# Second dense half: gate and up by seven products of 2x2 blocks, tokens in two halves

### What is the reference?

```python
D_MODEL = 1024
D_FF = 2816
DEEP_ALPHA = (2 * DEPTH) ** 0.25

def swiglu(x, w_gate, w_up, w_down):
    return (jax.nn.silu(x @ w_gate) * (x @ w_up)) @ w_down

def ffn_half_step(x, w_gate, w_up, w_down, g, b):
    return layer_norm(DEEP_ALPHA * x + 0.5 * swiglu(x, w_gate, w_up, w_down), g, b)
```

### What does the change do?

A new `ffn_seven` takes the place of `ffn` in the second dense half. It takes two blocks of hidden features at a time as a 2x2 problem: the weights' halves by inner dimension and by block, the activations' halves by inner dimension and by two quarters of the tokens (272 each). Seven products of combined operands and sums of the products give the four results of the 2x2 problem. The tokens are worked in two halves of 544, so each weight is loaded, combined and split twice. The first half's variances, transposes, scaling and stores are placed in blocks 12 to 15 of the 22, inside the second half's loop. The loop is unrolled. The old low and high buffers of the mixer's output are kept under plain and split names so that both types can use the memory.

```diff
+TOKS = NT // 2
+QT = NT // 4
+PARTS = 2
+PAIRS = FB // 2
+ORDER = (0, 3, 1, 2, 4, 5, 6)
+X_ORDER = ORDER
+BANK_OF = (0, 1, 2, 0, 1, 2, 3)
...
+            def pair(kind, j):
...
+                sp.wait_ge(wlo_done[kind], 7 * j)
+                w = w_gate if kind == "g" else w_up
+                sp.dma_start(view[kind], w[0, :, bass.ts(c, 2 * P)].rearrange("(k p) f -> p k f", p=P)
+                             ).then_inc(raw_in[kind], 16)
...
+        @block.gpsimd
+        def _(pool):
+            def mix(kind, j, n):
...
+                if n == 0:
+                    ins = pool.tensor_tensor(w_view(w_mixed, 2), a21, a22, ALU.add)
+                elif n == 1:
+                    ins = pool.tensor_tensor(w_sum[:, :].rearrange("p (k f) -> p k f", k=4),
+                                             w_view(w_mixed, 2), a11, ALU.subtract)
+                elif n == 2:
+                    ins = pool.tensor_tensor(w_view(w_mixed, 4), a11, a21, ALU.subtract)
+                else:
+                    ins = pool.tensor_tensor(w_view(w_mixed, 5), a12,
+                                             w_sum[:, :].rearrange("p (k f) -> p k f", k=4), ALU.subtract)
+                ins.then_inc(mixed[kind], 1)
...
+            def phase(kind, j):
+                nxt, jn = other[kind], j + (kind == "u")
+                mix(nxt, jn, 0)
+                mix(nxt, jn, 1)
+                fourth(kind, j)
+                mix(nxt, jn, 2)
+                cross(kind, j)
+                mix(nxt, jn, 3)
...
+        @block.tensor
+        def _(pe):
+            def product(kind, j, i):
+                grp = j // PAIRS
+                bank = ps[:, base[kind] + BANK_OF[i], 0:QT]
+                pe.wait_ge(wlo_done[kind], 7 * j + PLACE[i] + 1)
+                if j % PAIRS == 0 and kind == "g":
+                    pe.wait_ge(s["x_made"], 7 * grp + X_PLACE[i] + 1)
+                n_down = 8 * max(j - 1, 0)
+                if i in (0, 1, 2, 6) and j >= 1:
+                    pe.wait_ge(summed[kind], 5 * j - {0: 3, 1: 2, 2: 1, 6: 0}[i])
+                if n_down and i in (0, 2):
+                    pe.wait_ge(s["added"], n_down - 3 + (i == 2) + 2 * (kind == "u"))
+                if i == 3:
+                    pe.wait_ge(copied[kind], 2 * j + 1)
+                if i == 4:
+                    pe.wait_ge(summed[kind], 5 * j + 1)
+                if i == 5:
+                    pe.wait_ge(copied[kind], 2 * j + 2)
+                for k in range(4):
+                    for p, (w, x) in enumerate(((w_hi, xf_hi), (w_hi, xf_lo), (w_lo, xf_hi))):
+                        last = pe.matmul(bank, w[:, i, k * P:(k + 1) * P], x[:, i, k, :],
+                                         start=k == 0 and p == 0, stop=k == 3 and p == 2)
+                last.then_inc(filled[kind], 1)
...
+            def down(d):
+                grp, par = d // PAIRS, d % 2
+                pe.wait_ge(s["dlo_made"], 2 * d + 2)
+                pe.wait_ge(s["hlo"], d + 1)
...
+                for m in range(KT):
...
+                    if 8 * d + m - 3 > 0:
+                        pe.wait_ge(s["added"], 8 * d + m - 3)
+                    for t in range(2):
+                        for k in range(2):
+                            for p, (w, x) in enumerate(((wide[0], h_hi), (wide[0], h_lo), (wide[1], h_hi))):
+                                last = pe.matmul(ps[:, 2 * (m % 4) + t, 0:QT], w[:, k, m * P:(m + 1) * P],
+                                                 x[:, par, 2 * k + t, :], start=k == 0 and p == 0,
+                                                 stop=k == 1 and p == 2)
...
+            for j in range(last_j + 1):
+                gates(j)
+                if j >= 1:
+                    down(j - 1)
+            down(last_j)
...
+        @block.scalar
+        def _(act):
+            def high(kind, j, i):
...
+                if jb >= 0:
+                    act.wait_ge(filled[before], 7 * jb + i + 1)
+                act.activation(w_view(w_hi, i), src, ACT.Copy).then_inc(whi_done[kind], 1)
...
+            def phase(kind, j):
...
+                act.activation(first_p, ps[:, b, 0:QT], ACT.Copy).then_inc(copied[kind], 1)
+                high(nxt, jn, 0)
...
+                act.activation(third_p, ps[:, b + 2, 0:QT], ACT.Copy).then_inc(copied[kind], 1)
+                for i in (3, 1, 2):
+                    high(nxt, jn, i)
+                if j >= 1:
+                    down_high(2 * j - 2 + (kind == "u"))
+                for i in (4, 5, 6):
+                    high(nxt, jn, i)
...
+        @block.vector
+        def _(dve):
+            def phase(kind, j):
...
+                low(nxt, jn, 0)
...
+                dve.tensor_tensor(sum_u[:, :], first_p, ps[:, b + 1, 0:QT], ALU.add).then_inc(summed[kind], 1)
+                low(nxt, jn, 3)
...
+                dve.tensor_tensor(gate[:, 0, :] if kind == "g" else first_p, first_p, ps[:, b, 0:QT], ALU.add
+                                  ).then_inc(summed[kind], 1)
+                low(nxt, jn, 1)
+                low(nxt, jn, 2)
...
+                dve.tensor_tensor(sum_v, sum_u[:, :], ps[:, b + 1, 0:QT], ALU.add).then_inc(summed[kind], 1)
+                if j >= 1:
+                    down_low(2 * j - 2 + (kind == "u"))
+                low(nxt, jn, 4)
...
+            low("g", 0, 0)
+            for k in range(4):
+                scale(0, k)
+            low_x(0, 0)
+            for k in range(4, KT):
+                scale(0, k)
+            low("g", 0, 3)
+            low("g", 0, 1)
+            dve.wait_ge(s["shifted_in"], KT)
+            t1, t2 = x_mixed[:, 2], x_mixed[:, 1]
+            dve.tensor_tensor(t1, res[:, 0:4, QT:2 * QT], res[:, 0:4, 0:QT], ALU.subtract).then_inc(s["x_mixed"], 1)
+            dve.wait_ge(s["x_mixed"], 1)
+            dve.tensor_tensor(t2, res[:, 4:8, QT:2 * QT], t1, ALU.subtract).then_inc(s["x_mixed"], 1)
+            for i in X_ORDER[1:4]:
+                low_x(0, i)
...
             with nc.cleanup_on_exit():
-                ffn(nc, "ffn2", a["ffn2_w_gate"], a["ffn2_w_up"], a["ffn2_w_down"], res, mix_hi, mix_lo,
-                    raws, ident, ones_mean, rstd_tok, weigh=True,
-                    store=(a["ln3_g"][0], a["ln3_b"], out["y_prompt"], out["y_sample"]),
-                    fresh=Fresh(gb, shift[:, 0, :], rows, rstd))
+                ffn_seven(nc, "ffn2", a["ffn2_w_gate"], a["ffn2_w_up"], a["ffn2_w_down"], res, mix_hi, mix_lo,
+                          mix_hi_plain, mix_lo_plain, raws, ident, ones_mean, Fresh(gb, shift[:, 0, :], rows, rstd),
+                          (a["ln3_g"][0], a["ln3_b"], out["y_prompt"], out["y_sample"]))
```

More of the change, by code:

```diff
@@ L65, in sem, with twin @@
         return self.nc.alloc_semaphore(f"{self.name}_{name}")
+def twin(sc, name, shape):
+    with ExitStack() as brief:
+        plain = Scope(sc.nc, brief, sc.name, side=sc.side).sb(f"{name}_plain", shape)
+    return plain, sc.sb(name, shape, F32R)
 class Named(dict):
@@ L775, in _, with first_pair @@
                 per_chunk(dve, gates, down, centre_all, lambda: down_lo(0))
+TOKS = NT // 2
[3 more added lines that the diff above has]
+ORDER = (0, 3, 1, 2, 4, 5, 6)
+PLACE = {i: n for n, i in enumerate(ORDER)}
+X_ORDER = ORDER
+X_PLACE = PLACE
+BANK_OF = (0, 1, 2, 0, 1, 2, 3)
+OUT_TILES = (((0, P), (P, P), (2 * P, P), (3 * P, P), (4 * P, TOKS - 4 * P)),
+             ((TOKS, P), (TOKS + P, P), (TOKS + 2 * P, P), (TOKS + 3 * P, PROMPT - TOKS - 3 * P), (PROMPT, SAMPLE)))
+def first_pair(sc, name):
+    return {k: sc.sb(f"{name}_raw_{k}", [P, 2 * D]) for k in "gu"}
@@ L3561, in decoder_step @@
                     m = Scope(nc, ctx, "mixer")
-                    mix_hi = m.sb("mix_hi", [P, KT, TP], F32R)
-                    mix_lo = m.sb("mix_lo", [P, KT, TP], F32R)
+                    mix_hi_plain, mix_hi = twin(m, "mix_hi", [P, KT, TP])
+                    mix_lo_plain, mix_lo = twin(m, "mix_lo", [P, KT, TP])
                     q = Scope(nc, c3, "att").sb("q", [P, 4, NT])
@@ L3576, in decoder_step @@
             res = Scope(nc, c2, "second").sb("res", [P, KT, TP])
-            raws = first_weights(Scope(nc, c2, "second"), "ffn2")
+            raws = first_pair(Scope(nc, c2, "second"), "ffn2")
             rstd_tok = Scope(nc, c2, "second").sb("rstd_tok", [P, TILES])
@@ L3583, in decoder_step @@
                              gb, a["ln2_g"], a["ln2_b"],
-                             lambda eng, sem: load_first(eng, raws, a["ffn2_w_gate"], a["ffn2_w_up"], sem), rows)
+                             lambda eng, sem: load_first_pair(eng, raws, a["ffn2_w_gate"], a["ffn2_w_up"], sem), rows)
             with nc.cleanup_on_exit():
-                ffn(nc, "ffn2", a["ffn2_w_gate"], a["ffn2_w_up"], a["ffn2_w_down"], res, mix_hi, mix_lo,
-                    raws, ident, ones_mean, rstd_tok, weigh=True,
-                    store=(a["ln3_g"][0], a["ln3_b"], out["y_prompt"], out["y_sample"]),
-                    fresh=Fresh(gb, shift[:, 0, :], rows, rstd))
```

(3 more changed lines are left out.)

656 lines of the change are left out of this document (added).

### What did one profiled run look like?

How to read it: one execution, slowest core, us unless ns; L and a number is a source line. 1 busy time by engine, 2 the same in 40 slices (tenths; PEclk the granted TensorE clock), 3 DMA queues, 4 the chain that set the end, 5 groups by cost and what they waited for, 6 DMA issues and landing times. The chain is left out here.

```text
span 3019.0 us, 44482 instructions
## 1 busy us (share of the span) xinstructions
PE 2785.3 (92%) x17300; PEld 2557.1 (85%) x17300; DVE 1537.9 (51%) x2426; ACT 879.9 (29%) x1450; POOL 281.5 (9%) x509
## 2 busy tenths in 40 slices
PE   7999999999989999968788788797899999999998
PEld 6999999999988799943588655466899999999998
DVE  5333333333465688847777578454464333333336
ACT  2111111111133567712355544352231111111113
POOL 0000000000510000005000000572000000000000
PEclk9999999999989999958899899898999999999999
DMA  3111111111222122225110201685011111111111
GB/s 111 57 42 43 42 43 43 42 43 49 71 84 65 44 73 75 92 80 120 42 39 23 58 15 32 178 238 151 20 51 56 43 42 50 43 43 43 49 36 60
DMA packets 257182, 190.97 MB, mean 63 GB/s; under 512 B 55440, under 2 KB 234848, under 8 KB 256967
## 3 DMA queue, kind: packets, MB, share of 16 engines
q1 hardware_dynamic: 201606, 104.69, 12.2%
q0 software_dynamic: 24672, 72.00, 7.4%
q10 hardware_dynamic: 30688, 11.27, 1.4%
HBM read 161.67 MB, written 26.22 MB: 62 GB/s over the span
## 5 line engine op out<-in xcount | busy, mean ns | idle before, releaser
L681 DVE TENSOR_TENSOR ffn_hidden<-ffn_hidden,ffn_ps_b 128x1092 f32<-128x1092 f32 x44 | 56.9, 1292 | 382.7 <-PE ffn_ps_b L86 382.7
L510 ACT ACTIVATE ffn_hi_d<-ffn_raw_d,ffn_row_mean 128x1024 fp32r<-128x1024 f32 x40 | 46.1, 1152 | 579.0 <-DVE ffn_row_mean L615 579.0
L528 ACT ACTIVATE ffn_h_hi<-ffn_hidden 128x1092 fp32r<-128x1092 f32 x44 | 49.2, 1118 | 480.1 <-DVE ffn_hidden L681 480.1
L251 POOL DMA_DIRECT2D ffn_raw_d<-in_ffn_w_down x40 | 21.2, 531 | 1554.7 <-DVE ffn_lo_d L624 1412.5
L86 PE MATMUL ffn_ps_a<-mixer_mix_hi,ffn_hi_g 128*128 128x364 f32 x528 | 118.2, 332 | 10.6 <-DVE mixer_mix_lo L749 8.0
L86 PE MATMUL ffn_ps_a<-first_x_hi,ffn_hi_g 128*128 128x364 f32 x528 | 118.1, 332 | 10.0 <-DVE ffn_lo_g L609 5.9
L86 PE MATMUL ffn_ps_a<-first_x_lo,ffn_hi_g 128*128 128x364 f32 x528 | 117.1, 330 | 0.0
L86 PE MATMUL ffn_ps_a<-mixer_mix_lo,ffn_hi_g 128*128 128x364 f32 x528 | 117.1, 330 | 0.0
L86 PE MATMUL ffn_ps_a<-mixer_mix_hi,ffn_lo_g 128*128 128x364 f32 x528 | 116.8, 330 | 0.0
L86 PE MATMUL ffn_ps_a<-first_x_hi,ffn_lo_g 128*128 128x364 f32 x528 | 116.7, 330 | 0.0
L86 PE MATMUL ffn_ps_b<-mixer_mix_lo,ffn_hi_u 128*128 128x364 f32 x528 | 116.2, 328 | 0.0
(11 more groups left out here) (721 smaller groups left out, 6945.0 us busy)
## 6 DMA issues: line engine op xcount, KB each, us to landing
ffn_raw_d<-in_ffn_w_down POOLq DMA_DIRECT2D x40, 512.0 KB, 3.8
first_ffn_raw_g<-in_ffn_w_gate SPq DMA_DIRECT2D x21, 512.0 KB
first_ffn_raw_u<-in_ffn_w_up SPq DMA_DIRECT2D x21, 512.0 KB, 3.8
second_ffn_raw_g<-in_ffn_w_gate SPq DMA_DIRECT2D x21, 512.0 KB
second_ffn_raw_u<-in_ffn_w_up SPq DMA_DIRECT2D x21, 512.0 KB, 3.8
scratch_qkv<-first_res POOLq DMA_DIRECT2D x12, 544.0 KB, 3.0
delta_cur<-scratch_qkv SPq DMA_DIRECT2D x8, 768.0 KB, 5.2
ats_k_raw<-in_cache_k POOLq DMA_DIRECT2D x96, 64.0 KB, 3.1
```

The lines of the kernel that those rows point to most:

```text
L251: eng.dma_start(dst, src).then_inc(raw_in[kind], 16)
L510: act.activation(d_hi[:, k, :], raw["d"][:, :], ACT.Identity, bias=row_mean[:, k:k + 1]).then_inc(whi_done["d"], 1)
L528: act.activation(h_hi[:, par, fb, :], act_buf[:, fb, :], ACT.Copy).then_inc(hhi_done, 1)
L681: dve.tensor_tensor(hid, hid, ps_b[:, :, 0:SL], ALU.mult).then_inc(mul_done, 1)
```

### How long did it take before?

| what | value |
|---|---|
| time, median of 3 runs | 3022.59 us (3014.84 to 3024.17) |
| span of the profiled execution | 3019.0 us |
| PE busy | 2785.3 us (92%), 17300 matmuls |
| PEld (weight loads, overlap PE) busy | 2557.1 us (85%) |
| DVE busy | 1537.9 us (51%) |
| ACT busy | 879.9 us (29%) |
| POOL busy | 281.5 us (9%) |
| DMA | 190.97 MB, 63 GB/s on average |
| second dense half, by the chain of waits | 2185.3 us to the end of the span |

### What did the forecast say?

The prediction took TensorE to bound the second dense half; -38 (matmuls) +6 (loop waits) +6 (first half's norm) +9 (start) -7 (end) = -24 us from 3022.6, giving 2998 us, range 2970 to 3025.

### Faster or slower?

Change in run time: +7.7%.

The changed kernel took 3252.84 us (median; 3252.18 to 3254.89), the kernel before 3023.38 us in the same comparison: a ratio of 1.0766, with a 95% interval of 1.0746 to 1.0786. It is 230 us slower.

A forecast was written before the change was run, and what follows sets the result against it.

The forecast's parts named there:

- The narrow matmul: Second dense half: 272-column matmuls take about 129 ns, about 21 ns of it fixed; 787 us becomes 749 us, 38 us saved.
- What is added mostly hides: Per block, VectorE's some 24 us and GpSimd's 15 us of added work mostly hide under about 34 us of TensorE.
- 6 us for waits in the loop: Loop of the second dense half: 6 us allowed for waits.
- 6 us for the first half's norm inside the second half: First half's transposes and variances, placed within the second half: 6 us allowed.
- 9 us at the start: First block waits for seven split combinations of x, about 20 us of VectorE: some 9 us lost.
- 7 us at the end: Only five tiles of nine remain behind the last matmul: variances and scaled rows shrink by about 7 us.
- The strongest rival that the forecast named: Weight load not hidden under 272 columns, or VectorE's sums late every block: 87 us, about 3080 us; slower overall 0.14.

### Why was the prediction wrong?

The forecast was 2998 us, 24 us faster; the kernel took 3252.84 us, 230 us slower. The step that failed is that the work added to VectorE and GpSimd mostly hides under TensorE: the forecast allowed 6 us of waits for it, and nothing for what the two engines do to each other. The main cause is GpSimd's combinations of the weights: with them left out the kernel took 3085.65 us, which is 167 us less. Of that, some 113 us is contention: GpSimd instructions that read two operands and VectorE instructions that read two operands from SBUF, the on-chip memory that holds the tiles, hold each other up. With the combinations still made, but unread, the kernel took 3197.66 us; with GpSimd fills at the same places, which read nothing, 3084.84 us. The remaining 55 us is that the combinations arrive late.

Step by step:

- *The narrow matmul.* Forecast: 129 ns at 272 columns, from 128-column matmuls elsewhere, hence 749 us for 5808 of them against 787 us before. Measured: 125.5 ns where nothing is waited for (36 in 4.51 to 4.52 us), or 729 us. The weight load does hide under 272 columns. The direction held, and 58 us were there to be won, 20 us more than forecast. The fixed part that was to eat most of the saving is hardly there: 125.5 ns at 272 columns and 165.7 ns at 362.7 put it at about 5 ns (an estimate), not 21. The Trainium skill (TensorE: Matmul & The Clock Gate, Back-to-back issue gap) gives N/2.4 + 2.5 ns for the isolated gap of a matmul, an estimate of 115.8 ns at 272 columns; the trace has 9.7 ns more.
- *"What is added mostly hides."* This is the step that failed. VectorE's 24 us and GpSimd's 15 us per block were each far under TensorE's 34 us, and were added up from durations that other work in the kernel before had shown. Together, VectorE was busy 29.0 us per block and GpSimd 18.5 us. Without the combinations VectorE was busy 23.4 us, so its sum of single durations was right, and what it missed is what one engine does to the other. The Trainium skill (SBUF — State Buffer, Who interferes with whom) says that a VectorE instruction with two SBUF inputs contends with a GpSimd instruction that reads SBUF, and not with one that only writes it. The runs agree in both directions: a low part took 1.14 to 1.26 us beside unread combinations and 0.75 to 0.81 us beside fills; and VectorE's addition with one operand in PSUM, TensorE's result memory, and one in SBUF took 0.72 us in all of them.
- *6 us for waits in the loop.* A busy share says nothing on when a result is there. The combinations were made in the low parts' memory, so they could begin only when the running block's third product was done, stretched over 10 us, and ended where ScalarE's and VectorE's in-order queues carried their lateness on to SiLU, to the copy of up's first product and to TensorE: 3.90 us idle in most blocks, then matmuls 0.23 us apart for some 5 us, the granted clock at its lower level. With memory of their own and an early start the kernel took 3193.09 us, 60 us less. Moving only that copy ahead took it to 3222.34 us, because the next wait, for VectorE's first sum of up, took its place. Even without any combination some 46 us of waits for VectorE's additions, low parts of down and first sums remain (27.4 + 12.6 + 6.0 us in the run that also left the first half's norm out), where the kernel before waits 4.3 us for its additions.
- *6 us for the first half's norm inside the second half.* With the combinations left out, leaving out this norm too took the kernel from 3085.65 to 3027.68 us: 58 us. The transposes need PSUM banks that the loop's products use, and TensorE waits until ScalarE has read them, whose scaled rows stand in its queue behind the loop's work. In the changed kernel these waits take 29.0 us in two pieces and 8.2 us more, and a wait for the square root 8.0 us. The stores do not all hide either: in the longest wait, 18.0 us, ScalarE idles 5.3 us until an earlier row has been stored and its buffer is free (a transfer of 7.08 us).
- *9 us at the start.* TensorE waits for VectorE's low parts of the split tokens 23.3 us in two pieces, against 8.0 us before, and 19.7 us when GpSimd makes no combinations: 15 us, of which 12 us do not hang on the combinations. The mechanism was right and the term too small.
- *7 us at the end.* From the end of the last down product to the end of the span it is 17.2 us (3233.6 to 3250.8) against 24.1 us (2994.9 to 3019.0): 7 us, right.

In sum, the combinations cost 167 us and the first half's norm 58 us. With both gone the kernel is still 8 us slower than the kernel before (3027.68 us against 3019.71): the 58 us that the matmuls save and the 7 us at the end are used up by 12 us at the start, some 42 us more of other waits in the loop, and some 19 us to which no run here gives a cause (estimates from the figures above). The contention and the lateness were separated in one order only (first the waiting taken away, then the reads); in the other order the shares may differ, and their sum is the 167 us. The strongest rival that the forecast named was a weight load that does not hide, or sums of VectorE that come late in every block, at 87 us and about 3080 us (its own terms give 3085). The weight load hides. Late sums do belong to the loss, but that price is less than half of it, and the rival has no contention in it.

### What carries over to other kernels?

When work is handed to GpSimd because it is idle, look first at what VectorE runs beside it: two-operand work out of SBUF on both is not two engines' worth, and durations from stages where each ran without the other must not be added as they stand. A scheme that saves an eighth of the columns of some products has a budget of a few microseconds per block (here 58 us over 22 blocks, 2.6 us each), so write down for each block when the last helper result is ready, through every in-order queue that it passes, and compare that with when TensorE asks for it. Work moved from the tail under a loop pays for PSUM banks, for its place in the loop's queues and for row buffers that wait for a store.

### What did the runs show of the hardware that was not expected?

Contention goes both ways and can cost about as much as the work: VectorE's low part of 512 columns went from 0.69 us to 1.80 us at worst, GpSimd's sum of 272 columns from 1.02 to 1.75 us on average, and GpSimd's combination of 512 columns to 2.12 us on average where one beside little else took 1.29 us. Fills of 1536 columns on GpSimd (1385 ns each) left the loop's block at 36.29 us, against 36.18 us with no combinations at all. And TensorE's waits cost more than their length: after 3.90 us of idling the next 22 matmuls started 0.23 us apart instead of 0.125 us, and of the 11.3 us that a block lost, 6.7 us was idle time and 4.6 us the lower level of the clock.
